# Latent attention: the values of four heads in one 512-column product, formed in the first head

**Profiler page.** How to read it: one execution, slowest core, us unless ns; L and a number is a source line. 1 busy time by engine, 2 the same in 40 slices (tenths; PEclk the granted TensorE clock), 3 DMA queues, 4 the chain that set the end, 5 groups by cost and what they waited for, 6 DMA issues and landing times.

```text
span 1058.9 us, 21783 instructions
## 1 busy us (share of the span) xinstructions
PE 1032.1 (97%) x8214; PEld 948.2 (90%) x8214; DVE 669.7 (63%) x1102; ACT 556.9 (53%) x1010; POOL 414.2 (39%) x281
## 2 busy tenths in 40 slices
PE   9899999999999999899999999999999999999997
PEld 7799699999988998699999997899999999999996
DVE  4555767677666666776776756766676555554445
ACT  5455665555555554756555566644443355554443
POOL 1000234433352334334333454865754375533331
PEclk9999999999999999999999999999999999999999
DMA  8333466665543544266656534233213244446551
GB/s 327 122 116 129 134 216 187 197 196 173 172 173 104 162 134 144 98 217 196 198 178 205 171 102 158 102 121 114 87 61 120 81 138 152 150 138 217 190 179 48
DMA packets 45993, 161.75 MB, mean 153 GB/s; under 512 B 5233, under 2 KB 5489, under 8 KB 45809
## 3 DMA queue, kind: packets, MB, share of 16 engines
q1 hardware_dynamic: 44784, 156.79, 45.3%
q0 software_dynamic: 1152, 4.19, 1.2%
HBM read 159.91 MB, written 1.05 MB: 152 GB/s over the span
## 4 chain that ended last, share of the span: by engine, by line
PE 89%; DVE 4%; POOL 2%; ACT 2%; issue 1%; DMA 1%; DVEq 0%; SPq 0%; ACTq 0%
PE work L400 14%; PE work L402 14%; PE work L401 14%; PE work L1777 9%; PE acc L400 6%; PE acc L401 6%; PE acc L402 5%; PE work L2499 4%; PE work L2511 3%; PE acc L2511 2%; POOL low L369 1%; PE acc L2028 1%; PE acc L2042 1%; PE acc L2044 1%; PE work L992 1%
## 5 line engine op out<-in xcount | busy, mean ns | idle before, releaser
L369 DVE TENSOR_TENSOR low<-raw,high 128x1024 fp32r<-128x1024 f32 (+2 forms) x185 | 273.7, 1487 | 160.9 <-ACT high L357 160.7
L369 POOL TENSOR_TENSOR low<-raw,high 128x1024 fp32r<-128x1024 f32 x108 | 263.1, 2440 | 286.1 <-ACT high L357 283.6
L357 ACT ACTIVATE high<-raw 128x1024 fp32r<-128x1024 f32 (+2 forms) x293 | 299.7, 1031 | 41.4 <-DMA raw<-in_w_out 25.0
L400 PE MATMUL work<-xh,high 128*128 128x256 f32 (+1 forms) x1032 | 289.9, 281 | 1.8 <-DVE v_sb L1469 1.7
L401 PE MATMUL work<-xl,high 128*128 128x256 f32 (+1 forms) x1032 | 287.9, 279 | 0.0
L402 PE MATMUL work<-xh,low 128*128 128x256 f32 (+1 forms) x1032 | 287.8, 279 | 0.0
L400 PEld LDWEIGHTS work<-xh,high 128*128 128x128 f32 (+1 forms) x1032 | 193.2, 187 | 8.7 <-issue 6.6
L401 PEld LDWEIGHTS work<-xl,high 128*128 128x128 f32 (+1 forms) x1032 | 193.3, 187 | 1.7
L402 PEld LDWEIGHTS work<-xh,low 128*128 128x128 f32 (+1 forms) x1032 | 193.3, 187 | 0.2
L1227 POOL TENSOR_TENSOR h<-gelu,cv 128x256 f32<-128x256 f32 x44 | 50.6, 1149 | 198.7 <-ACT gelu L1148 87.9
L1777 PE MATMUL work<-xh,high 128*128 128x256 f32 x256 | 76.7, 300 | 0.0
(11 more groups left out here) (393 smaller groups left out, 2197.3 us busy)
## 6 DMA issues: line engine op xcount, KB each, us to landing
raw<-in_w_ffn SPq DMA_DIRECT2D x132, 512.0 KB, 4.3
raw<-in_w_out SPq DMA_DIRECT2D x39, 512.0 KB, 4.1
raw<-in_w_att SPq DMA_DIRECT2D x32, 512.0 KB, 4.0
raw<-in_w_diff SPq DMA_DIRECT2D x31, 512.0 KB, 4.3
raw<-in_w_gdn SPq DMA_DIRECT2D x24, 512.0 KB, 4.0
raw<-in_w_mla SPq DMA_DIRECT2D x8, 512.0 KB, 3.6
raw<-in_w_gdnz SPq DMA_DIRECT2D x8, 512.0 KB, 3.6
raw<-in_w_mla SPq DMA_DIRECT2D x8, 384.0 KB, 3.1
```

The source lines that it names most:

```text
L357: act.activation(high[k][:, 0:w], raw[k][:, 0:w], ACT.Copy).then_inc(high_done[k], 1)
L369: eng.tensor_tensor(low[k][:, 0:w], raw[k][:, 0:w], high[k][:, 0:w], ALU.subtract).then_inc(low_done[k], 1)
L400: pe.matmul(out, lhs[0], rhs[0], start=start, stop=False)
```

**Old kernel.**

| what | value |
|---|---|
| median of 3 runs | 1061.26 us |
| span of the profiled execution | 1058.9 us |
| PE busy | 1032.1 us (97%) |
| PE weight loads busy | 948.2 us (90%) |
| DVE busy | 669.7 us (63%) |
| ACT busy | 556.9 us (53%) |
| GpSimd busy | 414.2 us (39%) |
| share of PE in the chain that ended last | 89% |
| granted PE clock | 9 tenths or more in every slice |

**Computes.**

```python
def mla_mixer(x, w_dq, q_norm_g, w_uq, w_dkv, kv_norm_g, w_ukv, w_o):
    ...
    cq = rms_norm(x @ w_dq, q_norm_g)
    q = (cq @ w_uq).reshape(b, s, H, MLA_NOPE + MLA_ROPE)
    ckv_kr = x @ w_dkv
    ckv = rms_norm(ckv_kr[..., :MLA_KV_LORA], kv_norm_g)
    kv = (ckv @ w_ukv).reshape(b, s, H, MLA_NOPE + MLA_V)
    k_nope, v = kv[..., :MLA_NOPE], kv[..., MLA_NOPE:]
    ...
    def block(args):
        qn, qr = args
        sc = (jnp.einsum('bqhd,bkhd->bhqk', qn, k_nope).astype(jnp.float32)
              + jnp.einsum('bqhr,bkr->bhqk', qr, k_rope).astype(jnp.float32)) * scale
        p = jax.nn.softmax(sc, -1).astype(v.dtype)
        return jnp.einsum('bhqk,bkhd->bqhd', p, v)

    o = merge_blocks(lax.map(block, (query_blocks(q_nope), query_blocks(q_rope))))
    return o.reshape(b, s, H * MLA_V) @ w_o
```

**Patch.** The value columns of `w_ukv` leave the per-head chunk 1, which becomes 128 columns wide, and form two chunks of their own, each for four heads (256 x 512), in slots 3 and 4. During head 0 PE makes the values of heads 0 to 3 and of 4 to 7 in 12 products of 512 columns each, into `acc`, and ACT copies them to `v_all`. All heads read `v_all`, and the per-head copy to `v_sb` is gone. In ACT's order the split of chunk 2 moves from before the copy of the turned probabilities (`prob_t`) to behind it. PE's loop over the heads is unrolled. The rest of the diff, not shown, renumbers the waits on `vev` in later layers.

```diff
...
@@ -65,7 +65,8 @@
     ph = dict(
         down_a=Phase("down_a", {k: MLA_DOWN for k in range(6)}, 1, gain_at=0),
         down_b=Phase("down_b", {k: MLA_DOWN for k in range(2)}, 1, gain_at=6),
-        mla=Phase("mla", {0: MLA_QB * 256, 1: MLA_KVB * 256, 2: 1024}, HEADS, lagging=(2,)),
+        values=Phase("values", {3: 1024, 4: 1024}, 1),
+        mla=Phase("mla", {0: MLA_QB * 256, 1: MLA_KVB * P, 2: 1024}, HEADS, lagging=(2,)),
         ffn0=Phase("ffn0", every, FFN_STEPS, (3,), (5,)),
         diff=Phase("diff", {k: 1024 for k in (2, 0, 1, 3)}, HEADS, (1, 3), (3,), 2, counts={3: HEADS - 1}),
         diff_last=Phase("diff_last", {2: 1024}, 1),
@@ -83,7 +84,8 @@
             p.base[k] = used[k]
             used[k] += p.count_of(k)
 
-    ph["down_a"].after, ph["down_b"].after, ph["mla"].after = [ph["down_b"]], [ph["mla"]], [ph["ffn0"]]
+    ph["down_a"].after, ph["down_b"].after = [ph["down_b"], ph["values"]], [ph["mla"]]
+    ph["values"].after, ph["mla"].after = [ph["mla"], ph["ffn0"]], [ph["ffn0"]]
     ph["ffn0"].after, ph["diff"].after, ph["diff_last"].after = [ph["diff"]], [ph["diff_last"], ph["ffn1"]], [ph["ffn1"]]
     ph["ffn1"].after = [ph["gates"], ph["gdn"], ph["gdnz"]]
     ph["gates"].after, ph["gdn"].after, ph["gdnz"].after = [ph["gdnz"]], [ph["att"]], [ph["att"]]
@@ -226,8 +228,9 @@
     uq = heads(f["mla_w_uq"][0], 192)
 
     uq = np.concatenate([uq, uq[..., 160:192], uq[..., 128:160]], 3)
-    chunks("mla", {0: uq, 1: heads(f["mla_w_ukv"][0], 256),
-                   2: rows(f["mla_w_o"][0])})
+    ukv = f["mla_w_ukv"][0].reshape(-1, HEADS, 2, P)
+    chunks("mla", {0: uq, 1: heads(ukv[:, :, 0].reshape(-1, D), P), 2: rows(f["mla_w_o"][0])})
+    chunks("values", {3 + n: heads(ukv[:, 4 * n:4 * n + 4, 1].reshape(-1, 512), 512) for n in range(2)})
     for layer in range(2):
         up = f["ffn_w_up"][layer].reshape(KB, P, 2, FFN_STEPS, 2, P)
         dn = f["ffn_w_down"][layer].reshape(FFN_STEPS, 2, P, D)
@@ -792,7 +795,7 @@
         dve.tensor_scalar(mean[:, 2:4], mean[:, 0:2], EPS, None, ALU.mult).then_inc(m["mean"], 1)
 
 
-    m = sems("m", "keys sq mean root cn turned xh xl clear_krev rope_k qk")
+    m = sems("m", "keys sq mean root cn turned xh xl clear_krev rope_k values")
     pad(32)
     cqh, cql = sb("cqh", [P, MLA_QB, TOK], F32R), sb("cql", [P, MLA_QB, TOK], F32R)
     ckh, ckl = sb("ckh", [P, MLA_KVB, TOK], F32R), sb("ckl", [P, MLA_KVB, TOK], F32R)
@@ -803,6 +806,7 @@
 
     qr_t = sb("qr_t", [P, TOK])
     q_sb, k_sb = sb("q_sb", [P, TOK]), sb("k_sb", [P, TOK])
+    v_all = sb("v_all", [P, NT, D])
     prob = sb("prob", [P, 4, TOK])
     prob_t = sb("prob_t", [P, NT, TOK])
     oh, ol = sb("oh", [P, TOK], F32R), sb("ol", [P, TOK], F32R)
@@ -941,20 +945,22 @@
             project_t(pe, W[0][:, 0:TOK], 0, 256, 0, (cqh, cql), MLA_QB)
             if isinstance(j, int) and j == 0:
                 pe.wait_ge(m["xl"], 5)
-            project_t(pe, W[0][:, TOK:2 * TOK], 1, 256, 0, (ckh, ckl), MLA_KVB).then_inc(m["qk"], 1)
-
-        def rotated_values(j):
-
+            project_t(pe, W[0][:, TOK:2 * TOK], 1, P, 0, (ckh, ckl), MLA_KVB).then_inc(used[1], 1)
+
+        def rotated(j):
 
             if not (isinstance(j, int) and j == 0):
-                pe.wait_ge(h["vev"], j)
+                pe.wait_ge(h["roped"], j)
             project_t(pe, W[1][:, 0:TOK], 0, 256, P, (cqh, cql), MLA_QB).then_inc(used[0], 1)
+
+        def values(n):
+
+            chunk_ready(pe, ph["values"], 3 + n, 0)
             for t in range(NT):
                 for b in range(MLA_KVB):
-                    last = mm3(pe, W[1][:, TOK + t * P:TOK + (t + 1) * P],
-                               (ckh[:, b, t * P:(t + 1) * P], ckl[:, b, t * P:(t + 1) * P]),
-                               wslot(1, b * 256 + P, b * 256 + 256), b == 0, b == MLA_KVB - 1)
-            last.then_inc(used[1], 1)
+                    last = mm3(pe, acc[:, 2 * n + t, :], (ckh[:, b, t * P:(t + 1) * P], ckl[:, b, t * P:(t + 1) * P]),
+                               wslot(3 + n, b * 512, b * 512 + 512), b == 0, b == MLA_KVB - 1)
+            last.then_inc(used[3 + n], 1)
 
         def head(i):
             pe.wait_ge(h["qkev"], i + 1)
@@ -971,41 +977,43 @@
             if not first:
                 chunk_ready(pe, ph["mla"], 2, i - 1)
                 pe.wait_ge(h["ol"], i)
-                if isinstance(i, int) and i == 1:
+                if i == 1:
+                    pe.wait_ge(m["values"], 2)
                     rows_out(pe, 2, oh, ol, True, False).then_inc(used[2], 1)
                 else:
                     rows_out(pe, 2, oh, ol, False, False).then_inc(used[2], 1)
             if more:
                 queries_keys(i + 1)
             if first:
-                rotated_values(1)
+                rotated(1)
+                values(0)
             pe.wait_ge(h["p"], i + 1)
             for t in range(NT):
                 for b in range(NT):
                     last = pe.transpose(W[3][:, b * TOK + t * P:b * TOK + (t + 1) * P], prob[:, t, b * P:(b + 1) * P], ident)
             last.then_inc(h["pt"], 1)
             if more and not first:
-                rotated_values(i + 1)
+                rotated(i + 1)
+            if first:
+                values(1)
             pe.wait_ge(h["ptev"], i + 1)
-            pe.wait_ge(h["vev"], i + 1)
+            if first:
+                pe.wait_ge(m["values"], 1)
             for b in range(NT):
-                last = pe.matmul(W[3][:, 0:TOK], v_sb[:, b, :], prob_t[:, b, :], start=(b == 0), stop=(b == NT - 1))
+                last = pe.matmul(W[3][:, 0:TOK], v_all[:, b, i * P:(i + 1) * P], prob_t[:, b, :], start=(b == 0), stop=(b == NT - 1))
             last.then_inc(h["pv"], 1)
 
         queries_keys(0)
-        rotated_values(0)
-        head(0)
-        head(1)
-        with pe.Fori(2, HEADS - 1) as r:
-            head(pe.snap(r))
-        head(HEADS - 1)
+        rotated(0)
+        for i in range(HEADS):
+            head(i)
         rows_out_end(pe, ph["mla"], 2, 2, oh, ol, (h["oh"], HEADS), (h["ol"], HEADS))
 
     def mla_act(act):
         split = hi_of(act)
 
         def take_qk(j):
-            act.wait_ge(m["qk"], j + 1)
+            act.wait_ge(used[1], ph["mla"].base[1] + j + 1)
             act.activation(q_sb[:], W[0][:, 0:TOK], ACT.Copy)
             act.activation(k_sb[:], W[0][:, TOK:2 * TOK], ACT.Copy).then_inc(h["qkev"], 1)
 
@@ -1019,10 +1027,16 @@
             last.then_inc(h["e"], 1)
             if more:
                 take_qk(i + 1)
-            if not first:
-                refill(split, ph["mla"], 2, i - 1)
+            if first:
+                act.wait_ge(used[3], ph["values"].base[3] + 1)
+                act.activation(v_all[:, :, 0:512], acc[:, 0:2, :], ACT.Copy).then_inc(m["values"], 1)
             act.wait_ge(h["pt"], i + 1)
             act.activation(prob_t[:], W[3][:].rearrange("p (b q) -> p b q", b=NT), ACT.Copy).then_inc(h["ptev"], 1)
+            if first:
+                act.wait_ge(used[4], ph["values"].base[4] + 1)
+                act.activation(v_all[:, :, 512:1024], acc[:, 2:4, :], ACT.Copy).then_inc(m["values"], 1)
+            else:
+                refill(split, ph["mla"], 2, i - 1)
             if more:
                 refill(split, ph["mla"], 0, i + 1)
                 refill(split, ph["mla"], 1, i + 1)
@@ -1032,6 +1046,8 @@
                 split(ph["ffn0"], 3, 0)
 
         take_qk(0)
+        for n in range(2):
+            split(ph["values"], 3 + n, 0)
         refill(split, ph["mla"], 0, 0)
         refill(split, ph["mla"], 1, 0)
         over(act, HEADS, head, 2)
@@ -1040,13 +1056,8 @@
         split = lo_of(dve)
 
         def rotate_queries(j):
-            dve.wait_ge(used[1], ph["mla"].base[1] + j + 1)
+            dve.wait_ge(used[0], ph["mla"].base[0] + j + 1)
             dve.tensor_tensor(qr_t[:], W[1][:, 0:TOK], cst("mla_rot"), ALU.mult).then_inc(h["roped"], 1)
-
-        def take_values(j):
-            if not (isinstance(j, int) and j == 0):
-                dve.wait_ge(h["pv"], j)
-            dve.tensor_copy(v_sb[:], W[1][:, TOK:2 * TOK].rearrange("p (t c) -> p t c", t=NT)).then_inc(h["vev"], 1)
 
         def head(i):
             first = isinstance(i, int) and i == 0
@@ -1070,12 +1081,12 @@
                 refill(split, ph["mla"], 2, i - 1)
             if more:
                 rotate_queries(i + 1)
-                take_values(i + 1)
             dve.wait_ge(h["oh"], i + 1)
             dve.tensor_tensor(ol[:], W[3][:, 0:TOK], oh[:], ALU.subtract).then_inc(h["ol"], 1)
 
         rotate_queries(0)
-        take_values(0)
+        for n in range(2):
+            split(ph["values"], 3 + n, 0)
         for k in range(2):
             refill(split, ph["mla"], k, 0)
         over(dve, HEADS, head, 2)
...
```

More of the change, by code:

```diff
@@ L1284, in values @@
             if not (isinstance(j, int) and j == 0):
-                pe.wait_ge(h["vev"], j + DIFF_SEEN)
+                pe.wait_ge(h["vev"], j)
```

(10 more changed lines are left out.)

**Effect.** Change in run time: +1.5%.

The changed kernel takes 1076.88 us (median of 6 runs), the kernel before in the same runs 1061.41 us: a ratio of 1.0148, 95% interval 1.0136 to 1.016, so 15.5 us slower.

The account below looks back on a forecast made before the run. PE was taken to bound the heads of latent attention, with the chain of waits through it. Head 0 +4.2, heads 1 to 6 +1.2, last head -0.3: +5.1 us on 1061.3, so 1066.4; predicted 1066.0 us, 1062.0 to 1069.0.

Parts of the forecast that it names:

- The work on PE: Values in latent attention: 96 products at 0.11 us become 24 at 0.23 us, 10.6 to 5.5 us, 5.1 us less.
- Head 0: Head 0 makes all values: PE work +2.9 us, idle about 2 us instead of 0.7, late oh and ol; +4.2 us.
- Heads 1 to 6: Heads 1 to 6: PE waits some 1.5 us for rotated queries; each 0.2 us longer, not 1.3 us less; +1.2 us.
- The last head: Last head of latent attention: prob_t no longer waits for a split, a gain of about 0.3 us.
- The strongest way to the other side: Rotation not held up, six heads each give back 1.3 us, head 0 costs +4.2: about 1057.5 us; faster 0.10.

**Why the prediction was wrong.**

The kernel became 15.5 us slower (1061.41 to 1076.88 us); the forecast was slower too, but by 5 us, 1066.0 us with a range of 1062 to 1069 us. The direction came out, the size did not. The prediction had four steps.

**The work on PE: right.** It said that 96 products of 128 columns at 0.11 us would become 24 of 512 columns at 0.23 us, 5.1 us less work. In the trace after, the 512-column products start 0.23 us apart; by groups of 12 the saving is 10.3 - 5.6 = 4.7 us.

**Head 0: this is the step that failed.** It said that PE would idle about 2 us in head 0 for the chunks of head 1's queries and keys, because two more splits stand ahead of theirs on ACT and DVE, and that head 0 would cost 4.2 us more in all. It had no term for the loads of these chunks, as if they were in memory by then. They weren't. SyncE issues the loads in one fixed order; the value chunks took slots 3 and 4, so the ffn's loads into those slots, which used to go out at 20.56 us with nothing to wait for, now waited for the value splits, and the loads of head 1 stood behind them. They went out at 40.19 us instead of 31.21 us, the larger one took 5.4 us to land instead of 3.1 us, and PE idled 8.6 us. This is the main cause of the measured outcome. With nothing changed but the place of the ffn's loads in SyncE's order, PE's idle stretch fell to 1.8 us and the kernel to 1068.37 us from 1077.04 us: 8.7 us of the 15.9 us that separated it from the 1061.13 us of the kernel before in those runs. In that kernel, head 0 costs (7.33 + 9.99) - (6.69 + 6.61) = 4.0 us more than before, near the forecast (each sum is the time from the first product of head 0's queries to head 1's, and from there to head 1's scores). It is made up of 2.9 us of work and 1.8 us idle for the chunks, less a wait of 0.7 us that is gone. The forecast had that 0.7 us as idle time for these chunks before; it was PE's wait for the turned probabilities (`prob_t`). It also put a delay by the late result of head 0 (`oh`, `ol`) here; it came in head 1.

Some of the 8.7 us is the granted clock (the share of the full clock that PE gets). After the idle stretch PE worked from 48 to 51 us at its lower level. With 8 products without use in the gap and the late load left as it was, the clock stayed up and the kernel took 1075.24 us, 1.8 us less. The Trainium skill, page "TensorE: Matmul & The Clock Gate", section "Loop structure matters more than you think", shows a loop with a long DMA wait between every matmul, in which the clock falls to half. Here one such wait did it: the trace has 0.50 granted from 45 to 50 us. The prediction had no term for the clock, and the 2 us of idle time that it expected would have needed none: with the load order mended PE idles 1.8 us, and the granted clock reads 1.00 in every stretch of 1 us of these heads.

**Heads 1 to 6: the mechanism right, the size too small.** It said that a head would take 0.2 us longer instead of 1.3 us less, because ACT now splits chunk 2 after copying `prob_t`, DVE's low part comes later, and the rotation of the next queries stands behind it. Measured: 10.34 us a head over heads 2 to 6 against 9.94 us, 0.4 us longer. PE waits 1.5 us for the rotated queries, as forecast; what was too small is the difference taken from it. The forecast set a start of the scores at 66.8 us against 66.62 us before, but 66.62 is where the chain's piece begins, and in PE's timeline these scores began at 66.46 us: 0.16 us more a head. Some 0.08 us more is PE's restart: after the wait the products behind the first two of the scores start 0.51 us after them, without one 0.43 us. Head 1 lost 0.7 us, of which 0.34 us is PE's wait for `ol`, behind ACT's second copy of values. So these heads cost 0.7 + 5 x 0.4 = 2.7 us, where the forecast had 1.2 us. The mechanism is shown by a run: with the load order mended and the rotation put ahead of the split in DVE's stream, a head takes 8.8 us and the kernel 1059.13 us, 9.2 us less than with the load order alone.

**The last head: off.** It was to gain 0.3 us, since `prob_t` no longer waits for a split; it takes 7.37 us from its scores to the copy of its result, against 7.29 us before (7.46 us from their start in PE's timeline). The wait for the split is gone from the chain, but the chain now goes through DVE's softmax, with a low part of 1.13 us between its steps.

The strongest way to the other side was that the rotation isn't held up, with 1057.5 us. With the load order mended and the rotation first, that kernel exists, and it took 1059.13 us, 0.18% under the kernel before (ratio 0.9982, 0.9972 to 0.9992). With both orders mended the change as a whole is thus worth some 2 us: heads 1 to 6 give back 0.8 to 1.2 us each, head 0 pays 4.0 us for the values of all, and the last head 0.7 us. No run takes the larger product apart from the rest of the change (the loop of PE written out, the copy to `v_sb` gone).

**What to carry to other kernels.**

When a change gives new data an old buffer slot, follow that slot in the stream of the engine that issues the loads, to its next user: a load that had nothing to wait for may now wait, and everything behind it in that stream waits too, whatever slot it is for. Check for each stream (here SyncE, ACT and DVE) what the moved instruction now stands ahead of; saved work on the bounding engine comes back only if every small step that releases its next product still comes in time. The Trainium skill, page "Perfetto Trace Analysis", section "Tensor Engine Instruction (MATMUL, LD_WEIGHTS)", calls ACT and DVE strict FIFO, and 9.2 us for swapping two DVE instructions in each head is what that is worth here.

**What the hardware showed beyond the expected.**

- After a wait of 1.5 us PE took 0.67 us from the start of the first two products of scores to their end, and 0.51 us to the start of the next; without a wait it took 0.59 us and 0.43 us, at the same granted clock of 1.00. Without a wait these products also start 0.16 us before the one ahead of them has ended.
- A plain float32 product of 512 columns costs two records of 0.43 us, 0.86 us in all (16 of them left 32 records in 13.73 us), against 0.23 us for one in float32r.
